# A two-layer encoder on eight cores: a lead array for the first input, softmax statistics turned on VectorE in 32x32 blocks, query quarters swapped by DMA, low rows on VectorE, the residual added by transposes

## The chip, the cores and the metric

The kernel runs on all 8 NeuronCores of one Trainium2 chip (two dies of four cores). Each core computes 128 of the 1024 tokens and nothing is exchanged between cores. The time of a run is that of its slowest core, in device microseconds. TensorE is written PE, VectorE DVE, ScalarE ACT, GpSimd POOL, SyncE SP (which only issues DMAs here).

## The reference, cut to what matters

```python
for i in range(2):
    if i == 0:                                  # differential attention
        h = rms_norm(x, attn_norm_g)
        q, k, v = split(h @ w_qkv)              # 8 heads, each two halves of 64; rotary on q and k
        p = softmax(q k^T)                      # per head, two maps over 1024 keys
        o = (p[0] - lam * p[1]) @ v             # then rms_norm over 128, times w_o
        x = x + o
    else:                                       # gated short convolution
        x = x + (b * dwconv3(c * u, conv_w)) @ w_out     # b, c, u = split(rms_norm(x) @ w_in)
    u = dwconv3(rms_norm(x) @ w_up, conv_w) + conv_b     # conv FFN, d_ff 2816
    x = x + (silu(gate) * val) @ w_down
return rms_norm(x, final_norm_g)
```

D is 1024, the sequence 1024, everything float32. A core works on its 128 tokens and 3 more on each side (W = 134 columns).

## The kernel before, in words

The program is written by hand: each engine has its own list of instructions in a fixed order, and semaphores tie them together. Activations stand with features on partitions (8 tiles `kt` of 128).

**Start.** The core needs keys and values for all 1024 tokens. The input `Xr` (8 tiles of 512 KB) and the key weights `Wkr` of the first two heads land in pieces, SP issuing some and ACT others. Products at full precision are made of three products in the faster format fp32r: ACT rounds to a high part (`XGh` at line 818, `Wkh` at 821 and 826, `Wvh` at 794), DVE subtracts it for a low part (`XGl` 1023, `Wkl` 1030 and 1036, `Wvl` 340). PE first runs 22 products on `ones` (line 572), then `first_k` for heads 0 and 1 (line 438, 96 products of 512 columns), then `project_v` (line 497). ACT squares the input tiles, DVE adds them up (line 1057), and PE sums over partitions (line 583) and, for a factor per token on partitions (`rcol`), once more in 8 products of 2 columns (line 588). DVE then computes the rotary tables (lines 1067 to 1093). PE projects the queries (line 602, 128 instructions); their weights `wq` come by DMA (line 392) into `Xr`, whose tiles must have been summed first. DVE rotates: for a key head it multiplies a copy by cosines and a copy with swapped quarters (made by 4 DMAs from `rot0` to `rot1`, line 368) by sines (lines 1100 to 1105); for queries it reads PSUM with shifted partitions (lines 1115 to 1121, 18 instructions).

**Heads.** For each head h PE computes scores (line 524), and between them, by the list `STEPS`, runs the key projection of head h+2 (48 products) and one tile of value projection (24 products). Three small steps of softmax stand at fixed places in this list, and PE executes in order, so what comes behind a small step waits with it: "T" (line 531) transposes the column maxima, "M" (line 538) spreads the maximum over partitions, "D" (line 545) sums exponentials by a product with `ones`. DVE folds the scores (lines 1141 to 1145), reduces (1152), subtracts the maximum (1155), rotates keys of head h+1, folds the exponentials, splits key weights (1041), takes the reciprocal (1174), weighs (1176, 1178).

**Rest.** After the output projection the two FFNs (line 689 up, 668 down) and the convolution stream their weights through a ring of 13 slots. In the last FFN the down product is done by rows (lines 726 to 728): each row tile `f` of w_down is split by ACT into `row_hi` (line 971), and the low part `row_lo` (line 347) is made by POOL for f = 0 to 12 and by DVE for f = 13 to 21. The residual `XO` is added into the same PSUM banks by products with the identity (line 745).

## Time and profile before

| | |
|---|---|
| median of 3 runs | 563.51 us (562.86 to 563.7) |
| the profiled execution | 564.24 us; its slowest core 0: span 562.4 us |
| spans of the other cores | 558.6 to 561.4 us |
| PE busy on core 0 | 552.1 us (98%), DVE 340.4 (61%), ACT 206.9 (37%), POOL 52.5 (9%) |
| mean granted clock of core 0 | 0.996 |

The span is measured from the first to the last instruction of a core; the time of the run is 1.8 us more. "Busy" of PE means that a matmul is in flight, so overlapping ones count once. All times below are of this one execution, of core 0 where no other is named, counted from the start of its span.

### The profile page before, as it was taken

Reading aid. Unit: us, or ns where it says so; the run is one execution under the profiler, and the core shown is the slowest. Engines: PE = TensorE matmul, PEld = TensorE weight load, DVE = VectorE, ACT = ScalarE, POOL = GpSimd, SP = SyncE. Lnnn points to the kernel's source line nnn. Section 1 sums busy time; section 2 is a strip of 40 time slices with the busy share of each in tenths; the row PEclk is TensorE's granted clock in tenths of the full one; section 3 lists DMA queues with packets and bytes.
Section 4 is the critical chain, followed back from the end, with each engine's and each line's share of the span. In section 5 each row is a group of like instructions: output and inputs, shape, how many; then the busy total and the mean of one; then the engine's idle time right before and its main releaser. Section 6 shows DMA issues by size and latency. Waiting matters only on the chain.

```text
span 562.4 us, 9605 instructions; the slowest of 8 cores (558.6 to 562.4 us)
## 1 busy us (share of the span) xinstructions
PE 552.1 (98%) x3970; PEld 504.1 (90%) x3970; DVE 340.4 (61%) x614; ACT 206.9 (37%) x359; POOL 52.5 (9%) x65
## 2 busy tenths in 40 slices
PE   8899999999999999999999999999999999999986
PEld 7688978888898888899999999999999999999874
DVE  3678887889889678642455554000433165588893
ACT  4873423334351423333533333001001264444591
POOL 0000000000000000004000000111000300155550
PEclk9899999999999999999999999999999999999999
DMA  8978501121630113069999999999999999644660
GB/s 224 309 175 253 123 0 35 42 75 38 186 76 1 39 37 113 0 183 311 336 337 340 343 336 334 311 345 340 325 337 337 339 299 284 219 150 152 189 223 37
DMA packets 20715, 114.36 MB, mean 203 GB/s; under 512 B 2624, under 2 KB 4288, under 8 KB 11456
## 3 DMA queue, kind: packets, MB, share of 16 engines
q1 hardware_dynamic: 19808, 111.92, 62.8%
q10 hardware_dynamic: 864, 1.84, 1.0%
q8 instruction: 31, 0.51, 0.4%
q14 instruction: 12, 0.10, 0.1%
HBM read 109.03 MB, written 0.52 MB: 195 GB/s over the span
## 4 chain that ended last, share of the span: by engine, by line
PE 75%; DVE 10%; ACT 5%; DMA 5%; issue 2%; POOL 1%; SPq 0%; POOLq 0%; ACTq 0%; DVEq 0%
PE PS L689 30%; PE PS L438 12%; PE PS L497 11%; PE PS L668 10%; DVE T L1229 4%; PE PS L557 3%; PE PS L625 3%; DMA rot<-rot 3%; PE PS L524 3%; DMA Xr<-x 2%; DVE Xr L1057 2%; ACT XGh L818 1%; DVE Kb L1118 1%; POOL row_lo L347 1%; ACT Xr L798 1%
## 5 line engine op out<-in xcount | busy, mean ns | idle before, releaser
L689 PE MATMUL PS<-XG,ring 128*128 128x134 f32 (+2 forms) x1792 | 203.6, 275 | 0.0
L689 PEld LDWEIGHTS PS<-XG,ring 128*128 128x128 f32 x1792 | 203.1, 190 | 0.0
L1229 DVE SCALAR_TENSOR_TENSOR T<-raw,par,T 128x132 f32<-128x132 f32 (+1 forms) x176 | 68.8, 438 | 10.3 <-ACT T L951 7.6
L951 ACT ACTIVATE T<-raw,par 128x132 f32<-128x132 f32 (+1 forms) x88 | 41.8, 491 | 47.6 <-DVE raw L1217 47.6
L1217 DVE TENSOR_TENSOR raw<-PS,Rm 128x134 f32<-128x134 f32 (+1 forms) x88 | 24.5, 291 | 57.2 <-PE PS L689 42.5
L668 PE MATMUL PS<-H,ring 128*128 128x132 f32 (+1 forms) x480 | 54.2, 276 | 0.0
L668 PEld LDWEIGHTS PS<-H,ring 128*128 128x128 f32 x480 | 54.0, 190 | 0.0
L497 PE MATMUL PS<-Wvh,XGh 128*128 128x512 f32 x128 | 52.4, 409 | 0.0
L497 PE MATMUL PS<-Wvl,XGh 128*128 128x512 f32 x128 | 50.0, 391 | 0.0
L497 PE MATMUL PS<-Wvh,XGl 128*128 128x512 f32 x128 | 50.0, 391 | 0.0
L438 PE MATMUL PS<-XGh,Wkh 128*128 128x512 f32 x128 | 44.3, 407 | 2.0 <-ACT XGh L818 1.8
L438 PE MATMUL PS<-XGl,Wkh 128*128 128x512 f32 x128 | 43.2, 399 | 0.5 <-DVE XGl L1023 0.5
L438 PE MATMUL PS<-XGh,Wkl 128*128 128x512 f32 x128 | 42.8, 395 | 0.0
L1198 DVE TENSOR_TENSOR XO<-PS,XO 128x134 f32<-128x134 f32 (+2 forms) x24 | 7.0, 296 | 52.2 <-PE PS L668 45.2
L347 POOL TENSOR_TENSOR row_lo<-ring,row_hi 128x1024 fp32r<-128x1024 f32 x13 | 31.8, 2454 | 59.8 <-ACT row_hi L971 59.8
L1293 POOL TENSOR_TENSOR acc<-XO 128x134 f32<-128x134 f32 (+2 forms) x3 | 1.2, 408 | 384.7 <-DVE XO L1198 384.7
L867 ACT ACTIVATE Sc<-Sc 128x2144 f32<-128x2144 f32 x8 | 16.0, 2000 | 44.0 <-DVE Sc L1155 44.0
L438 PEld LDWEIGHTS PS<-XGh,Wkh 128*128 128x128 f32 x128 | 24.4, 191 | 8.4 <-issue 2.7
L438 PEld LDWEIGHTS PS<-XGl,Wkh 128*128 128x128 f32 x128 | 24.3, 190 | 6.7 <-DVE XGl L1023 1.5
L438 PEld LDWEIGHTS PS<-XGh,Wkl 128*128 128x128 f32 x128 | 24.4, 191 | 5.3 <-DVE Wkl L1036 0.2
L861 ACT ACTIVATE Sc<-PS 128x804 f32<-128x804 f32 (+1 forms) x24 | 16.7, 768 | 33.7 <-PE PS L524 33.7
L932 ACT ACTIVATE XG<-XO,par 128x134 f32<-128x134 f32 (+2 forms) x24 | 9.5, 404 | 53.0 <-DVE XO L1198 52.8
(131 smaller groups left out, 728.1 us busy)
## 6 DMA issues: line engine op xcount, KB each, us to landing
ring<-up SPq DMA_DIRECT2D x44, 1024.0 KB, 23.0
ring<-cin SPq DMA_DIRECT2D x8, 1536.0 KB, 37.2
ring<-down SPq DMA_DIRECT2D x8, 1408.0 KB, 28.8
ring<-rows SPq DMA_DIRECT2D x22, 512.0 KB, 4.4
Wvr<-wv SPq DMA_DIRECT2D x4, 1024.0 KB, 14.7
rot<-rot SPq DMA_DIRECT2D x32, 128.0 KB, 2.3
Wkr<-wk SPq DMA_DIRECT2D x6, 512.0 KB, 4.0
ring<-wo SPq DMA_DIRECT2D x2, 1536.0 KB, 9.1
```

The costliest lines, as they stand in the source:

```text
L347: eng.tensor_tensor(row_lo[sl][:, :], ring[sl][:, 0:D], row_hi[sl][:, :].bitcast(F32), ALU.subtract).then_inc(made, 1)
L438: return pe.matmul(bank((2 if h == 0 else 0) + half), w[h % 2][:, kt * P:(kt + 1) * P], x[:, kt, half * HALF:(half + 1) * HALF], start=kt ...
L497: ins = pe.matmul(v_ps(b, t), x[:, kt, c], w[:, kt, :], start=kt == 0 and w is Wvh and x is XGh, stop=kt == KT - 1 and x is XGl)
L524: ins = pe.matmul(scores_ps(b, t1 - t0)[:, c, (t - t0) * W:(t - t0 + 1) * W], Kb[h % 2][rows, t * P:(t + 1) * P], Q[rows, h, :], start=Tru ...
L557: ins = pe.matmul(av_ps(h), V[:, t, h * VD:(h + 1) * VD], A[:, h % 4, t, :], start=t == 0, stop=t == TT - 1)
L625: ins = pe.matmul(dense_ps(0, m), ring[u % SLOTS][:, c:c + P], YQ[:, kt, :], start=kt == 0, stop=kt == KT - 1)
L668: ins = pe.matmul(dense_ps(s, m), ring[u % SLOTS][:, c:c + P], src(kt), start=kt == 0, stop=kt == n_in - 1)
L689: ins = pe.matmul(bank(b)[:, 0:W - 2 * s], ring[u % SLOTS][:, c:c + P], XG[:, kt, own(s)], start=kt == 0, stop=kt == KT - 1)
L861: act.activation(Sc[h % 2][:, t0:t1, :].rearrange("p t (c n) -> p c t n", c=2), scores_ps(b, t1 - t0).rearrange("p c (t n) -> p c t n", n= ...
L951: act.activation(T[p % 2][kind][:, 0:n - 2], raw[p % 2][kind][:, 1:n - 1], ACT.Identity, bias=ffn_col(l, p, kind, 3), scale=ffn_col(l, p, ...
L1217: dve.tensor_tensor(raw[p % 2][kind][:, 0:n], bank(2 + 2 * (p % 3) + kind)[:, 0:n], Rm[:, own(s)], ALU.mult).then_inc(raw_made, 1)
L1229: dve.scalar_tensor_tensor(out=t, in0=raw[p % 2][kind][:, off:off + n - 2], scalar=ffn_col(l, p, kind, c), in1=t, op0=ALU.mult, op1=ALU.ad ...
```

## The change

1. **Lead array.** The first weights of both key heads, the gains and the first input tile stand side by side in one new array `lead`; its first part (776 columns, 397 KB) is one DMA, and the rest of `x` and `wk` is reordered, `wk` in three pieces instead of two. DVE instead of ACT rounds the first key weights. PE's opening products are 5 on `ones` in float32 and 18 in fp32r (9 of 134 columns, 9 of 268). DVE's additions of squares stand partly ahead of the value weights' splitting.
2. **Token factors.** `rcol` is made by 8 transposes of the finished factor (32 partitions each) in place of 8 products and a second logarithm and exponential. PE does this after the third value tile; ACT evacuates the first value tiles after the tables of sines.
3. **Queries.** ACT copies the query groups from PSUM to SBUF (3 copies), SP swaps their quarters with 4 DMAs per group, and DVE needs 3 instructions per group instead of 6. The swap of key head 0 is issued ahead of the query weights. The order on DVE is k0, q0, k1, q1, q2.
4. **Softmax.** DVE turns the folded row (padded to 288 columns) in nine 32x32 blocks, reduces each block, PE gathers over the four 32-partition groups by one product of 36 columns (maximum, "M") or 9 columns (sum, "D") with a constant 0/1 matrix, DVE finishes on 9 columns (maximum over four, or the reciprocal) and turns the result back in a second block transpose that spreads it. "T" is gone.
5. **Low rows** are all made by DVE: f = 0 to 9 in the FFN's loop, the others behind it.
6. **Residual.** The 8 products with the identity carry `is_transpose=True`.

```diff
+SQ = 32
+BLOCKS = (N2 + SQ - 1) // SQ
+NB = BLOCKS * SQ
+QUADS = P // SQ
...
-PE_WARM = 22
+ROWS_FROM = FT - SLOTS + 2
+PE_WARM = 5
+PE_WARM_R = 9
...
+        lead = at("lead", [P, N_LEAD], o_s - 4 * L_X)
+        lead_wk = [lead[:, c:c + WK_FIRST] for c in (L_WK, 0)]
...
+            sp.dma_start(lead[:, L_GAIN:L_X + HALF], lead_in[:, L_GAIN:L_X + HALF]).then_inc(lead_landed, 16)
+            sp.dma_start(lead[:, 0:L_GAIN], lead_in[:, 0:L_GAIN]).then_inc(wk_first_landed, 16)
+            sp.dma_start(Xr[:, 1, HALF:S], x_in[1, :, HALF:S]).then_inc(x_landed[1][1], 16)
+            for h in range(2):
+                load_wk_part(h, slice(WK_FIRST, WK_MID), wk_mid_landed[h])
+            load_x(3)
+            for h in range(2):
+                load_wk_part(h, slice(WK_MID, D), wk_landed[h])
+            for kt in range(5, KT):
+                load_x(kt)
             sp.dma_start(par[:, 0:C_FFN], params_in[:, 0:C_FFN]).then_inc(gains_in, 16)
-            load_wk_part(0, slice(0, WK_FIRST), wk_first_landed[0])
-            load_wk_part(1, slice(0, WK_FIRST), wk_first_landed[1])
-            load_wk_part(0, slice(WK_FIRST, D), wk_landed[0])
-            load_wk_part(1, slice(WK_FIRST, D), wk_landed[1])
-            for kt in range(3, KT):
-                load_x(kt)
...
+            swap_k(0)
             for i, (h0, h1) in enumerate(Q_GROUPS[0:2]):
                 sp.wait_ge(sq_added, (5, 7)[i])
                 sp.dma_start(Xr[:, 2 + h0:2 + h1, :], wq_in[:, h0:h1, :]).then_inc(wq_landed[i], 16)
+            def swap_q(g):
+                n = min(3, HEADS - 3 * g)
+                sp.wait_ge(q_copied, g + 1)
+                for q in range(4):
+                    o, i = slice(32 * q, 32 * q + 32), slice(32 * (q ^ 1), 32 * (q ^ 1) + 32)
+                    sp.dma_start(q_turned(g)[o, :], Q[i, 3 * g:3 * g + n, :].rearrange("p h n -> p (h n)")
+                                 ).then_inc(q_swapped[g], 16)
             for h in range(HEADS):
+                if h == 1:
+                    swap_q(0)
+                elif h == 2:
+                    swap_q(1)
+                    swap_q(2)
                 if h == 5:
                     sp.wait_ge(v_proj, TT)
                     load_wv(1)
                 if h + 2 < HEADS:
                     load_wk(h + 2)
-                swap_k(h)
+                if h:
+                    swap_k(h)
...
                     if n == 2:
                         pe.wait_ge(k_copied, 1)
                     elif n == 3:
-                        pe.wait_ge(ln_done, 2)
+                        pe.wait_ge(rcol_made, 1)
...
-            def turn_max(h):
...
-            def spread_sum(h):
-                pe.wait_ge(expsum_made, h + 1)
-                pe.matmul(bank(6, N2), ones[:, :], expsum[:, :], start=True, stop=True).then_inc(sum_spread, 1)
+            def gather_max(h):
+                pe.wait_ge(max_placed, h + 1)
+                pe.matmul(bank(6, QUADS * BLOCKS), lanes, placed[:, :], start=True, stop=True
+                          ).then_inc(max_gathered, 1)
+            def gather_sum(h):
+                pe.wait_ge(part_made, 2 * h + 2)
+                pe.matmul(bank(7, BLOCKS), lanes, part[:, :], start=True, stop=True).then_inc(sum_gathered, 1)
...
+            pe.wait_ge(const_set, 2)
+            for n in (W, N2):
+                for _ in range(PE_WARM_R):
+                    pe.matmul(bank(7, n), ones_r[:, 0:P], ones_r[:, 0:n], start=True, stop=True)
...
-            project_v(0, 2, range(0, 4))
+            project_v(0, 2, range(0, 2))
             pe.wait_ge(sq_added, KT - 1)
             for half in range(2):
                 ins = pe.matmul(bank(6 + half), ones[:, :], acc_all[:, half * HALF:(half + 1) * HALF],
                                 start=True, stop=True)
             ins.then_inc(sums_done, 1)
-            pe.wait_ge(k_copied, 1)
+            project_v(0, 2, range(2, KT))
+            pe.wait_ge(r_made, 1)
             for t in range(TT):
-                ins = pe.matmul(bank(3)[:, 2 * t:2 * t + 2], acc_all[:, t * P:(t + 1) * P],
-                                ones[:, 0:2], start=True, stop=True)
-            ins.then_inc(sums_done, 1)
-            project_v(0, 2, range(4, KT))
+                ins = pe.transpose(bank(3)[:, t * SQ:(t + 1) * SQ], R_all[0:SQ, t * P:(t + 1) * P],
+                                   ident[0:SQ, 0:SQ])
+            ins.then_inc(rcol_turned, 1)
...
                             pe.matmul(bank(kt // 4)[:, kt % 4 * P:(kt % 4 + 1) * P], XO[:, kt, own(3)], ident,
-                                      start=False, stop=False)
+                                      start=False, stop=False, is_transpose=True)
...
+            def copy_q(g):
+                n = min(3, HEADS - 3 * g)
+                act.wait_ge(q_proj, 3 * g + n)
+                act.activation(Q[:, 3 * g:3 * g + n, :], bank(Q_BANK[g], n * W).rearrange("p (h n) -> p h n", h=n),
+                               ACT.Copy).then_inc(q_copied, 1)
...
+            act.wait_ge(rcol_turned, 1)
+            act.activation(rcol[:, :], bank(3)[:, 0:TT * SQ].rearrange("p (t n) -> p t n", n=SQ)[:, :, 0], ACT.Copy
+                           ).then_inc(rcol_made, 1)
+            act.wait_ge(rcol_made, 1)
+            evacuate_v(0, 0)
             evacuate_v(0, 1)
+            copy_q(0)
             swap_k(1)
             split_wk(2)
-            for t in range(2, V_FIRST):
-                evacuate_v(0, t)
+            copy_q(1)
+            evacuate_v(0, 2)
+            copy_q(2)
+            evacuate_v(0, 3)
...
+            add_squares(1)
+            split_wv(dve, 0, 0)
+            add_squares(2)
+            split_wv(dve, 0, 1)
+            for kt in range(3, KT):
+                add_squares(kt)
...
-                src = bank(Q_BANK[g], n * W).rearrange("p (h n) -> p h n", h=n)
-                a, b = (Kb[1][:, o:o + n * W].rearrange("p (h n) -> p h n", h=n) for o in (0, HALF))
+                q = Q[:, 3 * g:3 * g + n, :]
+                turned_q = q_turned(g).rearrange("p (h n) -> p h n", h=n)
                 cosine, sine = (t[:, 0:W].rearrange("p (a n) -> p a n", a=1).to_broadcast([P, n, W])
                                 for t in (cos_r, sin_r))
-                dve.wait_ge(q_proj, 3 * g + n)
-                dve.tensor_tensor(a, src, cosine, ALU.mult).then_inc(q_part, 1)
-                for q in range(4):
-                    o, i = slice(32 * q, 32 * q + 32), slice(32 * (q ^ 1), 32 * (q ^ 1) + 32)
-                    ins = dve.tensor_tensor(b[o], src[i], sine[o], ALU.mult)
-                ins.then_inc(q_part, 1)
+                dve.wait_ge(q_swapped[g], 64)
+                dve.tensor_tensor(turned_q, turned_q, sine, ALU.mult).then_inc(q_part, 1)
+                dve.tensor_tensor(q, q, cosine, ALU.mult).then_inc(q_part, 1)
                 dve.wait_ge(q_part, 2 * g + 2)
-                dve.tensor_tensor(Q[:, 3 * g:3 * g + n, :], a, b, ALU.add).then_inc(q_made, 1)
-                dve.wait_ge(q_made, g + 1)
+                dve.tensor_tensor(q, q, turned_q, ALU.add).then_inc(q_made, 1)
...
+            def turn_and_reduce(count, col, op):
+                dve.wait_ge(col_made, count)
+                dve.transpose(turned[:, :], col[:, :]).then_inc(col_turned, 1)
+                dve.wait_ge(col_turned, count)
+                dve.tensor_reduce(part[:, :], turned[:, :].rearrange("p (j n) -> p j n", n=SQ), axis=AX_X, op=op
+                                  ).then_inc(part_made, 1)
+            def spread_stat(count):
+                dve.wait_ge(stat_made, count)
+                dve.transpose(row[:, :].rearrange("p (j n) -> p j n", n=SQ),
+                              stat[:, :].rearrange("p (j a) -> p j a", a=1).to_broadcast([P, BLOCKS, SQ])
+                              ).then_inc(row_made, 1)
+                dve.wait_ge(row_made, count)
...
-                fold(colmax[:, 0:N2], ALU.max, 0).then_inc(max_made, 1)
-                dve.wait_ge(max_turned, h + 1)
-                wait(dve, max_spread, h)
-                dve.tensor_reduce(mx[0:MAX_ROWS, :], bank(6)[0:MAX_ROWS, 0:3 * P].rearrange("p (c n) -> p c n", c=3),
-                                  axis=AX_X, op=ALU.max).then_inc(mx_made, 1)
-                dve.wait_ge(max_spread, h + 1)
-                dve.tensor_tensor(s[:, :, :], s[:, :, :], over_tiles(bank(7, N2)), ALU.subtract).then_inc(shifted, 1)
+                fold(colmax[:, 0:N2], ALU.max, 0).then_inc(col_made, 1)
+                turn_and_reduce(2 * h + 1, colmax, ALU.max)
+                dve.wait_ge(part_made, 2 * h + 1)
+                dve.tensor_tensor(placed[:, :].rearrange("p (g j) -> p g j", g=QUADS),
+                                  part[:, :].rearrange("p (a j) -> p a j", a=1).to_broadcast([P, QUADS, BLOCKS]),
+                                  con[:, C_QUAD:C_QUAD + QUADS].rearrange("p (g a) -> p g a", a=1
+                                                                          ).to_broadcast([P, QUADS, BLOCKS]),
+                                  ALU.mult).then_inc(max_placed, 1)
+                dve.wait_ge(max_gathered, h + 1)
+                dve.tensor_reduce(stat[:, :], bank(6, QUADS * BLOCKS).rearrange("p (g j) -> p j g", g=QUADS),
+                                  axis=AX_X, op=ALU.max).then_inc(stat_made, 1)
+                spread_stat(2 * h + 1)
+                dve.tensor_tensor(s[:, :, :], s[:, :, :], over_tiles(row[:, 0:N2]), ALU.subtract).then_inc(shifted, 1)
                 if 0 < h < HEADS - 1:
                     rotate_k(h + 1)
                 dve.wait_ge(exp_made, h + 1)
-                fold(expsum[:, :], ALU.add, 1).then_inc(expsum_made, 1)
+                fold(expsum[:, 0:N2], ALU.add, 1).then_inc(col_made, 1)
+                turn_and_reduce(2 * h + 2, expsum, ALU.add)
                 if h + 3 < HEADS:
                     split_wk(h + 3)
                 if h == 4:
             def weigh(h):
                 s = Sc[h % 2]
-                dve.wait_ge(sum_spread, h + 1)
-                dve.reciprocal(coef[:, :], bank(6, N2)).then_inc(coef_made, 1)
-                dve.wait_ge(coef_made, h + 1)
-                dve.tensor_tensor(s[:, :, :], s[:, :, :], over_tiles(coef[:, :]), ALU.mult).then_inc(weighted, 1)
+                dve.wait_ge(sum_gathered, h + 1)
+                dve.reciprocal(stat[:, :], bank(7, BLOCKS)).then_inc(stat_made, 1)
+                spread_stat(2 * h + 2)
+                dve.tensor_tensor(s[:, :, :], s[:, :, :], over_tiles(row[:, 0:N2]), ALU.mult).then_inc(weighted, 1)
...
             rotate_k(0)
-            for g in range(3):
-                rotate_q(g)
+            rotate_q(0)
             rotate_k(1)
+            rotate_q(1)
+            rotate_q(2)
+            dve.wait_ge(q_made, 3)
+            dve.memset(colmax[:, N2:NB], 0.0)
+            dve.memset(expsum[:, N2:NB], 1.0)
...
+                    if l and p > ROWS_FROM:
+                        low_rows(dve, p - 1 - ROWS_FROM)
...
-            for f in range(ROWS_POOL, FT):
-                low_rows(dve, f, rows_lo_dve)
+            for f in range(FT - 1 - ROWS_FROM, FT):
+                low_rows(dve, f)
...
-            for f in range(ROWS_POOL):
-                low_rows(pool, f, rows_lo_pool)
```

**PE in a head.** These are PE's rows around the two maximum steps of a head before the change; `Wvh` and `XGh` are value products, line 531 is "T" and line 538 "M":

```order
L497 MATMUL PS<-Wvh,XGl 128x512
L531 MATMUL PS<-con,colmax 90x128 x3
L497 MATMUL PS<-Wvh,XGh 128x512
L497 MATMUL PS<-Wvl,XGh 128x512
L497 MATMUL PS<-Wvh,XGl 128x512
L538 MATMUL PS<-con,mx 128x90 x3
L497 MATMUL PS<-Wvh,XGh 128x512
L497 MATMUL PS<-Wvl,XGh 128x512
```

and these are the same place now, where line 582 is the gathering product:

```order
L549 MATMUL PS<-Wvh,XGl 128x512
L582 MATMUL PS<-placed,con 128x36
L549 MATMUL PS<-Wvh,XGh 128x512
L549 MATMUL PS<-Wvl,XGh 128x512
L549 MATMUL PS<-Wvh,XGl 128x512
```

The first small step is gone, and one product of 36 columns stands where "M" stood. "D" is a product of 9 columns (line 587) where one of 268 stood, and stands six key products later.

**DVE in a head.** From the fold of the scores to the subtraction and the key rotation, before:

```order
L1141 TENSOR_TENSOR A<-Sc_109 128x1072
L1143 TENSOR_TENSOR A<-A 128x536
L1145 TENSOR_TENSOR colmax<-A 128x268
L1152 TENSOR_REDUCE mx<-PS 90x3
L1155 TENSOR_TENSOR Sc_109<-Sc_109,PS 128x2144
L1100 TENSOR_TENSOR Kb_66<-rot_64,table_61 128x1024
```

and now (`small` holds the folded and turned rows, `part` and `stat` are 9 columns wide):

```order
L1228 TENSOR_TENSOR small<-A 128x268
L1206 STREAM_TRANSPOSE small<-small 128x288
L1208 TENSOR_REDUCE part<-small 128x9
L1235 TENSOR_TENSOR placed<-part,con 128x36
L1241 TENSOR_REDUCE stat<-PS 128x9
L1213 STREAM_TRANSPOSE small<-stat 128x288
L1244 TENSOR_TENSOR Sc_110<-Sc_110,small 128x2144
```

One reduction of 384 columns became two transposes, two reductions and a multiplication. On the sum's side (in the diff) one transpose and one reduction are added ahead of the key weights' splitting, and the reciprocal of 268 columns is one of 9 columns followed by a transpose.

**SP's queue** at the query weights, before:

```order
L389 DMA par<-params 128x377
L392 DMA Xr<-wq 128x4096
L392 DMA Xr<-wq 128x2048
L354 DMA Wkr_58<-wk 128x1024
L368 DMA rot_65<-rot_64 32x1024 x4
L354 DMA Wkr_59<-wk 128x1024
L368 DMA rot_65<-rot_64 32x1024 x4
```

and now (`rot_66<-rot_65` are the key swaps, `small<-Q` the query swaps):

```order
L421 DMA par<-params 128x377
L396 DMA rot_66<-rot_65 32x1024 x4
L425 DMA Xr<-wq 128x4096
L425 DMA Xr<-wq 128x2048
L382 DMA Wkr_58<-wk 128x1024
L431 DMA small<-Q 32x402 x4
L382 DMA Wkr_59<-wk 128x1024
L396 DMA rot_66<-rot_65 32x1024 x4
L431 DMA small<-Q 32x402 x4
L431 DMA small<-Q 32x268 x4
```

The four swaps of key head 0 stand ahead of the two transfers of query weights, and 12 swaps of query quarters are new, one group ahead of the swaps of key head 1 and two behind them.

## Rows read from the trace of the kernel before

**Rows 1.** Waits of TensorE over the whole span, core 0: total us, times, longest.

```profile
PE PS L438 <- ACT XGh L818: 1.8, 1, 1.8
```

**Rows 2.** Line 497 up to 50 us, core 0, then core 3: ns, first and last start.

```profile
L497 PE MATMUL PS<-Wvh,XGh x20: 389/389/389, 35.3 to 48.2; 128*128 128x512 f32 x20
...
L497 PE MATMUL PS<-Wvh,XGh x22: 389/389/477, 31.7 to 49.5; 128*128 128x512 f32 x22
```

**Rows 3.** A window: busy PE, PEld, DVE, ACT, POOL, PEclk, DMA share, GB/s.

```profile
19.00:20.00 1.00, 1.00 (x4) 0.81 (x4) 1.00 (x2) 1.00 (x3) 0.00 (x0) 0.50 0.62 213
```

**Rows 4.** Tile Wvr up to 50 us, core 0: durations in ns, starts, landing.

```profile
L373 SPq DMA_DIRECT2D Wvr<-wv x2: 437/512/586, 7.0 to 7.4; - x2
...
L340 DVE TENSOR_TENSOR Wvl<-Wvr,Wvh x2: 2292/2292/2293, 30.6 to 33.3; 128x2048 fp32r<-128x2048 f32 x2
...
DMA to landing us min/median/max: 19.6/21.1/22.5
```

**Rows 5.** Line 392, the two large query weight transfers, core 0, then core 4.

```profile
L392 SPq DMA_DIRECT2D Xr<-wq x2: 328/328/328, 42.1 to 44.8; - x2
...
DMA to landing us min/median/max: 9.8/11.3/12.8
...
DMA to landing us min/median/max: 11.7/11.9/12.0
```

**Rows 6.** Timeline of PE: start, busy us, instruction, count.

```profile
50.59 1.84 PE L588 MATMUL PS<-ones,Xr 128*128 128x2 f32 x16
...
55.13 11.17 PE L602 MATMUL PS<-YQ,Xr 128*128 128x134 f32 x96
...
75.36 2.10 PE L524 MATMUL PS<-Q,Kb 64*128 64x134 f32 x32
```

**Rows 7.** Timeline of ACT and of SP's queue: start, us, count.

```profile
38.36 1.02 ACT L806 ACTIVATE rot<-PS 128x1024 f32<-128x1024 f32 x1
...
45.63 2.54 SPq L368 DMA_DIRECT2D rot<-rot  x4
```

**Rows 8.** The page's DMA issues: count, KB each, us to landing.

```profile
rot<-rot SPq DMA_DIRECT2D x32, 128.0 KB, 2.3
```

**Rows 9.** The chain that ended last, on PE, head 2: start, us.

```profile
121.93 0.33 PE PS L531 x3
...
122.96 0.39 PE PS L538 x3
...
132.27 0.45 PE PS L545 x2
```

**Rows 10.** Timeline of DVE, heads 1 and 2: start, busy us, idle before.

```profile
109.36 1.27 DVE L1141 TENSOR_TENSOR A<-Sc 128x1072 f32<-128x1072 f32 x1
...
122.30 0.55 DVE L1152 TENSOR_REDUCE mx<-PS 90x3 f32<-90x384 f32 x1 [1.13 <-PE PS L531]
...
123.39 2.39 DVE L1155 TENSOR_TENSOR Sc<-Sc,PS 128x2144 f32<-128x2144 f32 x1 [0.54 <-PE PS L538]
...
129.29 1.27 DVE L1141 TENSOR_TENSOR A<-Sc 128x1072 f32<-128x1072 f32 x1
...
132.83 1.83 DVE L1174 RECIPROCAL coef<-PS 128x268 f32<-128x268 f32 x1
```

**Rows 11.** Groups of DVE by form, 75 to 256 us: busy, mean ns, idle.

```profile
L1145 DVE TENSOR_TENSOR colmax<-A 128x268 f32<-128x268 f32 x8 | 3.5, 438 | 0.3
...
L1041 DVE TENSOR_TENSOR Wkl<-Wkr,Wkh 128x1024 fp32r<-128x1024 f32 x6 | 7.3, 1220 | 0.0
```

**Rows 12.** Timeline of PE in the last matrix product.

```profile
524.64 1.95 PE L745 MATMUL PS<-con,XO 128*128 128x128 f32 x16
...
543.21 0.47 PE L726 MATMUL PS<-row_hi,Hh 128*128 128x512 f32 x1 [1.41 <-POOL row_lo L347]
```

**Rows 13.** Timeline of DVE in the second FFN: without, and with, GpSimd at work.

```profile
488.14 1.33 DVE L1229 SCALAR_TENSOR_TENSOR T<-raw,par,T 128x128 f32<-128x128 f32 x4
...
522.01 2.90 DVE L1229 SCALAR_TENSOR_TENSOR T<-raw,par,T 128x128 f32<-128x128 f32 x4 [0.71 <-ACT T L951]
```

231 lines of the change are left out of this document (125 added, 106 removed).

## The prediction, made before the changed kernel ran

> **What bounds the kernel now.** I read the page first. PE is busy 98% of the span of the slowest core, DVE 61%, ACT 37%, so time can only come from three places: work taken off PE, a wait of PE, or a stretch in which PE's clock is low. The view of waits shows that PE waits little: its longest wait is 1.8 us for the rounding of the third input tile [rows 1], and the next one, 1.41 us near the end, is for POOL's `row_lo` [rows 12]. The clock is at its upper level (2.4 GHz) nearly everywhere; on core 0 a stretch behind the 1.8 us wait runs at 0.50, which is the lower level of 1.2 GHz [rows 3]. Then I compared cores. Core 0 starts its first value product at 35.3 us and core 3 at 31.7 [rows 2], and their spans are 562.4 and 558.6 us: nearly the whole spread between cores arises before that point. What comes later is one long list of PE work.
>
> But DVE is close behind PE in the heads. From fold to fold a head takes 129.29 - 109.36 = 19.93 us, and DVE idles only 1.13 us for "T" and 0.54 us for "M" in it [rows 10]. Whoever lightens PE there finds DVE next.
>
> **Start, up to the first value product.** The lead array brings the first product forward, the reordering feeds the next tiles. It cannot bring the value products forward without limit, because the value weights come in the same order as before, behind the same number of bytes: the second half was issued at 7.4 us and landed 22.5 us later [rows 4], at 29.9. ACT's rounding of it I take at 1.9 us (an estimate, a little under the 2.3 us of DVE's split [rows 4], which reads two inputs), and PE needs it 12 products after its first value product; one product is (48.2 - 35.3) / 57 = 0.226 us, since every third is listed [rows 2], so 2.7 us. So the first value product stands at 29.9 + 1.9 + 2.3 - 2.7 = 31.4 us at the earliest, against 35.3 on core 0. Whether the changed opening products leave a gap at the lower clock matters little here: the 96 key products take 96 x 0.226 = 21.7 us, and starting between 7 and 9 us (my estimate) they end at 29 to 31.
>
> **From there to the scores of head 0.** On core 0 the queries begin at 55.1 us [rows 6], 19.8 us after the first value product. The 16 instructions for `rcol` take 1.84 us busy and 1.70 start to start [rows 6]; 8 transposes limited by the same weight load take half, so 0.85 less. PE is then ready at 31.4 + 19.0 = 50.4. The query weights are not: they were issued at 42.1 and landed 9.8 us later [rows 5], at 51.9, with 3 us to spare. Now the four swaps of key head 0 stand ahead of them on SP. Those wait for ACT's copy, which ends at 39.4, and take 2.5 us to issue [rows 7]; so the query weights are issued at 41.9 as before, though the additions they also need are done earlier. With 9.8 us on core 0 and 11.7 on core 4 [rows 5] they land between 51.7 and 53.6. The slowest core decides, so I take 52.6: a new wait of 2.2 us on PE, which eats much of the gain. Behind it, on PE, stand all query products and value tile 3.
>
> The last query group ends 128 x 0.116 = 14.9 us later (11.17 us for 96 instructions [rows 6]), at 67.5. Then comes a chain that was DVE's alone: ACT's copy (0.5), four issues (2.5 us for four, so the last begins after 1.9 [rows 7]), landing 2.3 us behind it [rows 8], and three DVE instructions of 0.44 [rows 11], in all 6.0 us: 73.6. PE gets to the scores 75.36 - 55.13 = 20.2 us after the first query product [rows 6], at 72.8. So it waits 0.8 us more, and head 0 starts at 73.6 instead of 75.4: **-1.8 us**. The rotation itself is shorter on DVE by some 5 us (18 instructions become 9); that is not on PE's path, and it is what makes room for the transfers' latency.
>
> **The heads.** "T", "M" and "D" cost PE 0.33 + 0.39 + 0.45 = 1.17 us [rows 9]. The gathering products have 36 and 9 columns but load the full weights: the 16 instructions of 2 columns took 0.106 us each [rows 6], two of them make 0.21, and with 0.09 for the switch from fp32r and back I take 0.30 each. PE saves 0.57 us per head: 19.9 becomes 19.35.
>
> DVE in a head: 19.93 less the waits 1.13 and 0.54, the reduction 0.55 and the reciprocal 1.83 [rows 10] leaves 15.9. Added are four block transposes and two reductions of 288 columns. Neither kind of transpose is in this trace. The nearest row is a two-input operation on 268 columns at 0.44 [rows 11], so I take 0.46 each, 2.76 in all; below, an instruction with one input could take 0.3, above, twice the row, 0.9. Three short ones (multiplication, reduction of 36 columns, reciprocal of 9) cost some 0.2 each, and the way to PE and back 0.5, since 0.54 is what DVE waits for "M" [rows 10]. The sum is 15.9 + 2.8 + 0.55 + 0.5 = 19.7 us. That is 0.35 more than PE needs. So in heads 1 to 3, which rotate keys and split key weights on DVE, DVE becomes the bound and PE gets only about 0.2 us each; heads 4 to 7 have value products of the attention or lack the splitting, and PE keeps the full 0.57. Head 0 has no rotation and gains fully, and its first fold no longer starts late. Together 5 x 0.57 + 3 x 0.2, and 0.2 for the fold: **-3.7 us**.
>
> The Trainium skill, page Vector Engine (DVE) Microarchitecture Reference, section 3.8, says that the 32x32 transpose is pipelined at one element per cycle and lane. With the 0.96 GHz of the page VectorE: DVE Perf Modes 288 columns would then take an estimated 0.30 us; DVE's head would be 19.1, PE would stay the bound, and the total would come out 1.1 us lower.
>
> **Last FFN.** On DVE one step of the loop gains a `row_lo`, same shape as the 1.22 us split [rows 11]. But the four multiply-adds that took 1.33 us alone took 2.90 with POOL at work [rows 13], so DVE's step gets shorter by 1.57 - 1.22 = 0.35 on balance, and PE did not wait for the longer step. Behind the loop DVE makes 12 low rows of 1.22 us, and PE needs 6 x 0.226 = 1.36 us per tile and starts with those made long before. So the wait of 1.41 us and its wake-up go [rows 12]: **-1.6 us**. If PE did wait for DVE in the loop, the 10 steps that carry a low row would have to lose 0.16 us each to undo this.
>
> **Residual.** 16 instructions, 1.95 us busy and 1.70 start to start [rows 12], become 8 of the same weight load: **-0.85 us**. Below, nothing (if the mode changed no pass), above 1.3.
>
> **Sum.** -1.8 - 3.7 - 1.6 - 0.85 = -8.0 us on the profiled execution: span 554.4, run 556.2 instead of 564.2. That execution lies 0.7 above the median of the runs shown, so the forecast is **555.5 us**. A difference under 0.2% (1.1 us) is about what measurement cannot tell from none.
>
> **Rivals.** (1) The transfers come in time and the transposes are cheap: no 2.2 and 0.8 us of waits, DVE below PE (-1.1): 551.5 us. For it speaks core 3, which is early everywhere; against it the landing times of the query weights [rows 5], 0.16. (2) DVE is a harder bound: 0.6 us for each transpose and reduction adds 0.8 us to heads 1 to 3, and some to heads 5 and 6: 559 us, 0.12. (3) The start fails: data are late on one core, PE idles before or within the key products, and a stretch at 0.50 [rows 3] costs 1.5 to 2 us beyond the slack: 557.5 us, 0.10. (4) The other side: the block transposes are dear, twice the 0.46 us. Each head that is bound by DVE (six of them) then takes 1.84 us more, 11 us in all: 566.5 us. From 0.8 us per transpose on the change is no gain. Nothing in the trace shows such a price, and nothing excludes it: 0.04. (5) The gains are there but each is returned at the next wait, at the queries and in the heads, and only tail and residual remain with losses elsewhere: within 1.1 us, 0.03. (6) PE's clock falls behind the two groups of 8 transposes. The heads before hold 3 + 3 of them each [rows 9], 48 in all, and the mean granted clock of core 0 is 0.996 with them; if it fell to 0.50 [rows 3] twice, for some 3 us each, 3 us are lost: 558.5 us, 0.03. By the Trainium skill, TensorE: Matmul & The Clock Gate, part 4, transposes do not count as busy in the same way, and this is the case in which that would bite.
>
> **Chances.** Forecast 0.52, the others as given. Faster 0.52 + 0.16 + 0.12 + 0.10 + 0.03 = 0.93, same 0.03, slower 0.04. The range goes from rival 1 at 551.5 to a little past rival 2, 560.
>
> **What would show it.** First value product between 31 and 32 us on all cores. PE waiting at the first query product for `wq`, some 2 us, and before the scores of head 0 for DVE's `Q`. Heads 1 to 3 of 19.7 us with PE waiting under 0.5 us at the gathering product for `placed`; later heads without key rotation 0.57 shorter than before. `STREAM_TRANSPOSE` at 0.4 to 0.5 us, the multiply-adds of the last FFN near 1.3 us for four, and no wait among the row products. The prediction is wrong if PE waits for something I hold to be early (the key weights' middle part, the rows of w_down), or if a transpose costs over 0.6 us.

## The result, and the profile after

In the first comparison the changed kernel took 557.33 us (median of 6 runs) beside 563.61 us of the kernel before; the ratio is 0.989, with a 95% interval of 0.987 to 0.991. A second comparison gave 557.03 beside 563.48 us, ratio 0.989 (0.988 to 0.990). So 6.3 us went, where 8.0 were forecast.

The cores' spans come first. The lines are of the changed kernel's profiled execution, 557.36 us long.

```profile
core 0: 555.3 us, clock 1.000
...
core 2: 555.4 us, clock 0.999
core 3: 552.6 us, clock 1.000
...
core 7: 552.5 us, clock 1.000
```

The forecast was made against core 0 of the kernel before, the slowest of its execution. The start varies by core, so I read all eight cores of both executions at the same points of TensorE's list (the first start on the line in question). The table is worked out from the timelines; "mean" and "max" are over the eight cores, in us.

| | before | after |
|---|---|---|
| first value product, mean (max) | 33.1 (35.3) | 32.8 (34.0) |
| first query product, mean | 53.0 | 52.3 |
| scores of head 0, mean (max) | 73.3 (75.4) | 73.2 (74.6) |
| head 0's period (scores to scores), mean | 20.16 | 19.18 |
| scores of head 1 to scores of head 7, mean | 126.75 | 124.59 |
| scores of head 7 to the first row product, mean | 300.85 | 300.22 |
| first row product to the end, mean | 39.32 | 36.86 |

The last four rows differ between the cores of one execution by at most 0.4 us, except head 0's period before (19.92 to 21.12). Their differences sum to -0.98 - 2.16 - 0.63 - 2.46 = -6.2 us, which is the measured gain. The start to head 0's scores gives nothing on average, though the new opening is plainly there: the first key product starts at 7.5 us on average instead of 8.6.

The waits of TensorE on core 2, the slowest of the changed kernel (total us, times, longest), answer to [rows 1]:

```profile
PE PS L485 <- ACT XGh L864: 3.1, 2, 2.1
PE PS L549 <- DVE Wvl L368: 1.3, 2, 0.9
PE PS L614 <- DVE ones L1075: 1.1, 1, 1.1
PE PS L576 <- DVE Q L1191: 1.0, 1, 1.0
PE PS L582 <- DVE placed L1235: 0.6, 2, 0.3
```

There is no wait for `wq` (line 649), which I had forecast at 2.2 us, and none for `row_lo`. The key products wait longer for the rounded input than before (3.1 us in all against 1.8, each on its slowest core). New are the wait for `Wvl` ahead of the value products and the one for `Q`. Here are the first value products (line 549, first and last start up to 50 us) on cores 0, 2 and 7, which answer to [rows 2]:

```profile
L549 PE MATMUL PS<-Wvh,XGh x20: 388/389/792, 34.0 to 49.4; 128*128 128x512 f32 x20
...
L549 PE MATMUL PS<-Wvh,XGh x21: 389/389/792, 33.5 to 49.6; 128*128 128x512 f32 x21
...
L549 PE MATMUL PS<-Wvh,XGh x24: 389/389/792, 31.5 to 49.6; 128*128 128x512 f32 x24
```

Core 7 stands at my floor of 31.4 us, core 0 and core 2 do not. ScalarE's timeline on core 2 says why (start, busy us, idle before):

```profile
18.20 1.35 ACT L870 ACTIVATE Wkh<-Wkr 128x512 fp32r<-128x512 f32 x2 [0.96 <-DMA Wkr<-wk]
...
27.21 1.99 ACT L842 ACTIVATE Xr<-Xr 128x1024 f32<-128x1024 f32 x2
29.11 1.90 ACT L838 ACTIVATE Wvh<-Wvr 128x2048 fp32r<-128x2048 f32 x1
30.91 1.04 ACT L842 ACTIVATE Xr<-Xr 128x1024 f32<-128x1024 f32 x1
31.86 1.90 ACT L838 ACTIVATE Wvh<-Wvr 128x2048 fp32r<-128x2048 f32 x1
```

From the last piece of key weights on, ScalarE has no gap. The value weights had landed when it reached them; three squares (lines 842) stand ahead of and between the two roundings. On all eight cores the first value product follows the start of that key rounding by 15.1 to 15.4 us (34.02 - 18.82 on core 0, 33.48 - 18.20 on core 2, 31.49 - 16.41 on core 7): the start looks like the landing of a key piece plus a fixed list on ScalarE.

Ahead of head 0's scores, VectorE on core 2, then TensorE:

```profile
64.24 0.58 DVE L1191 TENSOR_TENSOR Q<-Q,small 128x402 f32<-128x402 f32 x1
64.73 1.22 DVE L1174 TENSOR_TENSOR Kb<-rot,table 128x1024 f32<-128x1024 f32 x1
69.06 1.23 DVE L1176 TENSOR_TENSOR rot<-rot,table 128x1024 f32<-128x1024 f32 x1 [3.11 <-DMA rot<-rot]
...
73.94 0.44 DVE L1191 TENSOR_TENSOR Q<-Q,small 128x268 f32<-128x268 f32 x1
```

```profile
74.43 0.84 PE L576 MATMUL PS<-Q,Kb 64*128 64x134 f32 x10 [1.03 <-DVE Q L1191]
```

The second and third query group stand behind key head 1 on VectorE, which waits 3.11 us for its swap. TensorE waits 1.03 us (0.2 to 1.1 by core).

The new instructions of the heads, VectorE by form, 75 to 256 us (busy us, mean ns, idle before), beside [rows 11]:

```profile
L1213 DVE STREAM_TRANSPOSE small<-stat 128x288 f32<-128x288 f32 x16 | 7.7, 479 | 0.6
L1206 DVE STREAM_TRANSPOSE small<-small 128x288 f32<-128x288 f32 x16 | 7.7, 478 | 0.5
...
L1208 DVE TENSOR_REDUCE part<-small 128x9 f32<-128x288 f32 x16 | 7.3, 454 | 0.6
...
L1264 DVE RECIPROCAL stat<-PS 128x9 f32<-128x9 f32 x8 | 1.7, 217 | 1.7 <-PE PS L587 1.6
L1241 DVE TENSOR_REDUCE stat<-PS 128x9 f32<-128x36 f32 x8 | 1.6, 198 | 4.0 <-PE PS L582 4.0
```

Last, the residual on TensorE (start, busy, count), where the 16 instructions of [rows 12] stood, and VectorE's step in the last feed-forward stage, which answers to [rows 13]:

```profile
519.87 1.03 PE L789 MATMUL PS<-con,XO 128*128 128x128 f32 x8
520.66 0.47 PE L773 MATMUL PS<-row_hi,Hh 128*128 128x512 f32 x1
```

```profile
490.11 0.29 DVE L1311 TENSOR_TENSOR raw<-PS,Rm 128x130 f32<-128x130 f32 x1 [0.30 <-PE PS L736]
...
490.52 1.33 DVE L1323 SCALAR_TENSOR_TENSOR T<-raw,par,T 128x128 f32<-128x128 f32 x4
491.76 0.28 DVE L1334 TENSOR_TENSOR Hl<-H,Hh 128x128 fp32r<-128x128 f32 x1
491.96 1.22 DVE L375 TENSOR_TENSOR row_lo<-ring,row_hi 128x1024 fp32r<-128x1024 f32 x1
```

The four multiply-adds are at 1.33 us again, the low row takes 1.22 us, and VectorE still idles 0.30 us for TensorE in each step.

### The profile page after: what moved, and what is told of

Same layout as the page of the kernel before. It is cut to its first block, busy times and chain, and to the rows that moved or that the text cites. A ratio compares the mean times of both kernels' runs of the same rounds, so it can differ in the third digit from the quotient of the medians.

```text
span 555.3 us, 9538 instructions; the slowest of 8 cores (552.5 to 555.4 us)
## 1 busy us (share of the span) xinstructions
PE 544.6 (98%) x3906; PEld 497.3 (90%) x3906; DVE 337.9 (61%) x682; ACT 210.1 (38%) x361; POOL 20.6 (4%) x52
## 4 chain that ended last, share of the span: by engine, by line
PE 83%; DVE 8%; DMA 3%; ACT 3%; issue 2%; SPq 1%; DVEq 0%; ACTq 0%
PE PS L736 36%; PE PS L549 13%; PE PS L715 10%; PE PS L485 8%; PE PS L599 3%; PE PS L672 3%; DMA Wkr<-wk 3%; PE PS L576 2%; PE PS L775 2%; PE PS L774 2%; PE PS L773 2%; PE PS L649 1%; ACT XGh L864 1%; DVE Sc L1266 1%; DVE A L1224 1%
## 5 line engine op out<-in xcount | busy, mean ns | idle before, releaser
L1323 DVE SCALAR_TENSOR_TENSOR T<-raw,par,T 128x132 f32<-128x132 f32 (+1 forms) x176 | 53.9, 349 | 5.3 <-ACT T L1012 1.6
L549 PEld LDWEIGHTS PS<-Wvh,XGh 128*128 128x128 f32 x128 | 24.1, 188 | 6.8 <-issue 1.5
L375 DVE TENSOR_TENSOR row_lo<-ring,row_hi 128x1024 fp32r<-128x1024 f32 x22 | 26.6, 1222 | 4.1 <-ACT row_hi L1030 4.0
L549 PEld LDWEIGHTS PS<-Wvh,XGl 128*128 128x128 f32 x128 | 24.0, 188 | 5.3
```

The source lines that it names most:

```text
L375: dve.tensor_tensor(row_lo[sl][:, :], ring[sl][:, 0:D], row_hi[sl][:, :].bitcast(F32), ALU.subtract).then_inc(rows_lo, 1)
L549: ins = pe.matmul(v_ps(b, t), x[:, kt, c], w[:, kt, :], start=kt == 0 and w is Wvh and x is XGh, stop=kt == KT - 1 and x is XGl)
L1323: dve.scalar_tensor_tensor(out=t, in0=raw[p % 2][kind][:, off:off + n - 2], scalar=ffn_col(l, p, kind, c), in1=t, op0=ALU.mult, op1=ALU.ad ...
```

## The experiments

**Each later part undone in the changed kernel.** `old_stats` takes the transposes T, M, the 268-column D and the step lists back from the kernel before:

```diff
-                turn_and_reduce(2 * h + 1, colmax, ALU.max)
...
+                dve.wait_ge(col_turned, h + 1)
+                dve.tensor_reduce(mx[0:MAX_ROWS, :], bank(6)[0:MAX_ROWS, 0:3 * P]...
```

> The changed kernel with the softmax statistics of before (three TensorE transposes T, three M, the 268-column D, no 32x32 transposes on VectorE) and the step lists of before; start, queries, low rows and residual stay changed. Theory: the 3.8 us that lie between head 0's scores and the end of head 7 (187.0 us after, 190.9 before) come from the statistics alone. So this stretch is 190.9 us again (190.5 to 191.2), PE's head period goes from 19.4 to about 20.0 us, PE's wait for VectorE's placed column in heads 1 to 3 is gone, and the time is 557.3 + 3.8 = 561.1 us. Rival: part of the 3.8 us came from the new start (data, clock and buffers that stand otherwise when the heads begin); then the stretch stays under 189 us and the time under 559.5 us.

Measured 560.74 us beside 563.02, ratio 0.9957 (0.9945 to 0.9969), 3.4 us above the 557.3 of the first comparison. Head 0's period is 19.90, head 1 to head 7 126.72, head 7 to the rows 300.83 us: the last two are as before within 0.03 us, and the three are together 3.5 us above the changed kernel. So 3.5 of the heads' 3.8 us come from the statistics. The rest is head 0's period, 20.16 us before and 19.90 here, which the new start and rotation give: for 0.26 us the rival holds. (The changed kernel was not timed in the same comparison as `old_stats`, `pool_rows` and `plain_residual`, so the stretches are the firmer measure.)

`pool_rows` puts the first 13 low rows back on POOL, `plain_residual` drops the transpose mode of the residual:

```diff
+            for f in range(ROWS_POOL):
+                low_rows(pool, f, rows_lo_pool)
```

```diff
-                                      start=False, stop=False, is_transpose=True)
+                                      start=False, stop=False)
```

> The changed kernel with the first 13 low rows of the last down projection back on POOL. Theory: the one wait of PE for POOL's low rows (1.4 us in the kernel before) comes back, the stretch from the first row product to the end goes from 37.0 to 38.4 us, VectorE's multiply-adds in the last feed-forward stage are lengthened again beside POOL's subtractions, and the time is 558.7 us (558.3 to 559.1). Rival: PE runs into something else there (a weight landing, h_lo), so that the low rows' place costs nothing: 557.3 us and the stretch at 37.0 us.

> The changed kernel with the eight residual products as plain fp32 matmuls again, not as transposes. Theory: start to start of the eight goes from 0.79 to 1.70 us and all of it is on TensorE's path, as nothing is waited for behind it: the stretch from the first row product to the end is 37.0 + 0.9 = 37.9 us, the time 558.2 us. Rival: PE waits behind them for h_lo, rows or the end on ScalarE, and takes it up: 37.0 to 37.2 us, 557.4 us.

`pool_rows`: 559.62 us, ratio 0.9938 (0.9926 to 0.9950), so 2.3 us above 557.3, not 1.4; first row product to the end 39.40 us instead of 36.86, so 2.5 us. `plain_residual`: 558.44 us, ratio 0.9916 (0.9903 to 0.9929), 1.1 us above; the stretch is 37.76, so 0.9 us. Yet with both undone (`start_only`, below) the stretch is 39.37 us, no longer than with `pool_rows` alone. TensorE's waits there on the slowest core of `pool_rows`, then of `start_only`:

```profile
PE PS L775 <- POOL row_lo L377: 2.1, 2, 1.7
```

```profile
PE PS L789 <- POOL row_lo L381: 1.4, 1, 1.4
```

POOL's low rows come at a fixed time: the last one ends 19.8 to 19.9 us after the first row product on every core of both runs. Where TensorE arrives 0.9 us sooner because of the short residual, it waits 0.7 us longer. So the residual is worth 0.9 us only once the low rows have left POOL, and the low rows 1.6 us with the plain residual (39.37 - 37.76) but 2.5 us with the short one. And POOL's subtractions slowed VectorE's four multiply-adds again; they did so throughout the last stage, with no wait of TensorE in it:

```profile
516.55 2.37 POOL L377 TENSOR_TENSOR row_lo<-ring,row_hi 128x1024 fp32r<-128x1024 f32 x1 [2.04 <-ACT row_hi L1035]
```

```profile
516.96 2.90 DVE L1328 SCALAR_TENSOR_TENSOR T<-raw,par,T 128x128 f32<-128x128 f32 x4 [0.71 <-ACT T L1017]
```

**The start alone, and all but the start.** `start_only` is the changed kernel with the three undoings above together; `old_start` is the kernel before with only those three parts of the change in it, so input order, sums and `rotate_q` are the old ones.

> The changed kernel with statistics, low rows and residual of before: only the start and the queries' rotation are new. Theory (parts add up): head 0's scores begin at 74.4 us as in the changed kernel, 0.9 us earlier than before, the heads take 190.9 us, the tail 39.2 us, and the time is 0.9 us below before: 562.7 us, ratio 0.998 to 0.999. Rival: the parts lean on each other (the earlier start meets the second weights' landings, or the low rows' POOL wait takes the gain in), and the time is that of before within 0.3 us or above it.

> The kernel before with only the later parts of the change: 32x32 transposes for the statistics, low rows on VectorE, residual by transposes. Input order, opening products, sums and the queries' rotation are those of before. Theory (the start is worth nothing): over the eight cores of one execution head 0's scores begin at 73.3 us on average with either start (before 71.8 to 75.4, after 71.7 to 74.6), so this kernel has the changed kernel's time, 557.3 us within 0.5 us; heads 143.8 us from head 0's scores to head 7's, tail 36.9 us. Rival (as forecast, the start is worth 0.9 to 1.8 us): 558.2 to 559.1 us.

`start_only` took 563.07 us beside 563.02, ratio 1.0003 (0.9993 to 1.0014). Alone, the new start is worth nothing that can be measured. Head 0's scores stand at 73.10 us on average, with a maximum of 75.59. On the core of that maximum, core 7, the clock fell behind a wait for the rounded input, as it had on core 0 before [rows 3]. Its waits, and a window (busy PE, PEld, DVE, ACT, POOL, granted clock, DMA share, GB/s):

```profile
PE PS L491 <- ACT XGh L883: 1.8, 1, 1.8
```

```profile
17.00:20.00 3.00, 2.77 (x8) 2.20 (x8) 2.83 (x5) 2.49 (x5) 0.00 (x0) 0.55 1.04 360
20.00:22.00 2.00, 2.00 (x9) 1.60 (x8) 2.00 (x4) 2.00 (x3) 0.00 (x0) 0.82 0.96 311
```

At 0.55 most of that window lies on the lower level of 1.2 GHz. The DMA engines' busy share is 0.96 to 1.04 in it, so the transfers fill them; that bandwidth and not order makes the tile late is an inference, not shown. Of seven executions with the new start, three hold one core with such a fall, four hold none. Of three with the old start, `before` holds two such cores (core 0, and core 4 from 10.8 us on), `old_start` one (core 6, from 11.2 us on) and `old_start_2` none.

`old_start` first ran on a chip whose granted clock was some 0.8 in the feed-forward stages, as did `v_first`, `q_before_k1` and a repeat of the changed kernel; the times of these four are left out, and only what lies ahead of head 7 is read. In `old_start` head 0's scores stood at 72.34 us on average, and head 0's period was 19.70 us (19.22 to 19.95). I ran it again beside the changed kernel:

> The changed kernel unchanged, once more, for its time beside the others on this chip: ratio to before 0.988 to 0.990, 557 us where before is 563.3. Head 0's scores between 71.5 and 75.6 us by core, 73.1 on average, heads 143.8 us from head 0's scores to head 7's, tail 36.9 us.

> Again the kernel before with only the later parts of the change (statistics, low rows, residual); start and queries are those of before. Theory (the start is worth nothing): head 0's scores at 72.3 to 73.3 us on average over the cores, the time that of the changed kernel within 0.5 us, ratio to before 0.988 to 0.990. Rival (as forecast, the start is worth 0.9 to 1.8 us): 0.9 to 1.8 us above the changed kernel, ratio 0.991 to 0.993.

The changed kernel took 557.03 us, `old_start_2` 558.05, ratios to before 0.9888 (0.9876 to 0.9901) and 0.9909 (0.9897 to 0.9922): the new start is worth 1.0 us beside the later parts, at the limit of what the two intervals tell apart. Neither theory said where it lies. Head 0's scores are not earlier with it (72.56 us on average in `old_start_2`, 72.67 in the changed kernel); but head 0's period is 20.11 us on average instead of 19.17, and 20.7 to 21.0 on four of the eight cores. TensorE's waits on one of them, core 3, from 60 to 223 us, and VectorE ahead of it:

```profile
PE PS L535 <- DVE placed L1157: 2.2, 3, 1.6
```

```profile
60.11 1.22 DVE L1093 TENSOR_TENSOR rot<-rot,table 128x1024 f32<-128x1024 f32 x1 [1.17 <-DMA rot<-rot]
...
70.22 1.77 DVE L1109 TENSOR_TENSOR Kb<-PS,table 32x268 f32<-32x268 f32 x4
...
74.96 1.23 DVE L1096 TENSOR_TENSOR Kb<-Kb,rot 128x1024 f32<-128x1024 f32 x1
...
77.43 1.27 DVE L1146 TENSOR_TENSOR A<-Sc 128x1072 f32<-128x1072 f32 x1
```

With the old rotation VectorE has three query groups and then key head 1 to do, and head 0's first fold waits behind them. But that list alone is not too long. Cores 0, 5 and 6 of the same execution do the same work, and head 0's period is 19.20 us there. The other five idle 0.54 to 1.93 us for the swap of key head 0 (the first of the lines above), and only they have a longer period, 19.85 us or more. `old_start` shows the same, smaller: 19.22 us on the one core without this idle, 19.63 to 19.95 with it. What goes with it is the swap's place in SP's queue. Time from issue to landing, `old_start_2` core 3 (behind the query weights), then the changed kernel's core 2 (ahead of them):

```profile
DMA to landing us min/median/max: 12.3/12.6/13.6
```

```profile
DMA to landing us min/median/max: 2.3/2.3/2.3
```

So what the change won at the start shows one head later. Two of its parts can have won it, the early swap of key head 0 and the work taken off VectorE. No run undoes one of them alone, so their shares are not shown.

**The orders.** Two changes of order aimed at the two new waits: in `v_first` ScalarE rounds the value weights ahead of three squares (and VectorE makes their second low part ahead of a sum of squares, not shown in the diff); in `q_before_k1` the second and third query group go ahead of key head 1.

```diff
             for kt in range(4, KT):
                 round_x(kt)
-                square(kt - 4)
-            square(KT - 4)
+                if kt < KT - 1:
+                    square(kt - 4)
             round_wv(0, 0)
-            square(KT - 3)
+            square(KT - 5)
             round_wv(0, 1)
```

```diff
             rotate_q(0)
-            rotate_k(1)
             rotate_q(1)
             rotate_q(2)
+            rotate_k(1)
```

> The changed kernel with ScalarE's two value-weight roundings ahead of three of the squares, and VectorE's second split ahead of a sum of squares. Theory: the first value product waits for ScalarE's serial list (15.3 us from the last key piece to it in every core), not for the landing of the value weights. With 1.9 us of squares taken out ahead of the first rounding the list is shorter, and the first value product begins as soon as the key products are done: 0.4 to 1.1 us earlier on the cores that wait for VectorE's split today (idle 0.4 to 1.5 us), nothing on the others; the second wait of 0.35 us goes too. Time 556.3 to 556.9 us, 0.4 to 1.0 below the changed kernel. Rival: the landing of the value weights, as the prediction had it, or the end of the key products bounds it: the interval from the last key piece stays 15.0 us or more and the time stays 557.3 us. Second rival: the squares come late, the sums or the query weights behind them land late, and PE waits there instead: same or slower.

> The changed kernel with the second and third query group swapped and rotated ahead of key head 1 (on ScalarE, SyncE and VectorE). Theory: PE's wait ahead of head 0's scores (0.2 to 1.1 us, 1.0 on the slowest core) is for VectorE, which stands 3.1 us at key head 1's swap; the wait goes, the scores follow the fourth value product at once, and the time falls by 0.5 to 1.0 us, to 556.3 to 556.8 us. Rival: key head 1's rotation now stands ahead of head 0's statistics on VectorE and gives it back: head 0's period goes from 19.2 to 20 us, time 557.3 us.

Both ran on that chip with the low clock. In `v_first` ScalarE begins the first value rounding 9.0 us after the last key piece on core 7 (25.41 - 16.44 us) where the changed kernel took 10.7 (27.12 - 16.41), and VectorE is done in time on all cores but one; still the first value product is at 31.13 us there and at 32.73 on average, because now the 96 key products end last. From the first value product to the first query product it takes 19.0 us on average instead of 19.5, head 0's scores stand at 72.58 us on average. Against 72.97 over the 56 cores of the seven executions with the new start that is 0.4 us, but those seven differ among each other by more (72.67 to 73.24). Two cores waited 1.1 and 0.2 us for `wq`, as the second rival had it. So the theory held for ScalarE's list and for the second wait, but ScalarE was only just the last, and a gain is not shown.

In `q_before_k1` the clock was at 0.81 from 25 us on on six cores. Cores 2 and 3 still had it in full at head 0, and there the rival came true. This is TensorE's wait on core 3, from 60 to 100 us:

```profile
PE PS L581 <- DVE placed L1234: 4.6, 1, 4.6
```

The clock then stood at 0.50 from 81.6 to 88.4 us, and head 0's period was 26.7 us instead of 19.2 (29.3 on core 2).

`orders` has both changes of order:

> The changed kernel with two orders altered: value-weight roundings ahead of three squares (and the second split ahead of a sum of squares), and the second and third query group ahead of key head 1. Theory: from the first value product to the queries 18.8 us instead of 19.5, and PE's wait ahead of head 0's scores is gone; head 0's scores stand at 72.0 us on average instead of 73.1, head 0's period stays 19.2 us, time 1.0 us below the changed kernel. Rival: key head 1's rotation, now behind the queries, delays head 0's statistics on VectorE and its period becomes 19.7 us or more; or the landings alone decide: no difference to the changed kernel.

From the first value product to the queries it takes 18.8 us on three cores, as the theory had it. On the other five TensorE waits 0.2 to 3.2 us for the query weights, the wait that I had forecast for the change itself; on core 1:

```profile
PE PS L648 <- DMA Xr<-wq: 1.3, 1, 1.3
```

Head 0's scores stand at 72.82 us on average, not at 72.0. Head 0's period came out at 26.7 us on core 0 and 26.5 on core 1, where the clock is full elsewhere. Core 0, waits of TensorE from 66 to 98 us, VectorE, and windows with the granted clock:

```profile
PE PS L581 <- DVE placed L1233: 4.4, 1, 4.4
```

```profile
74.44 1.23 DVE L1174 TENSOR_TENSOR rot<-rot,table 128x1024 f32<-128x1024 f32 x1 [2.79 <-DMA rot<-rot]
...
78.28 1.27 DVE L1222 TENSOR_TENSOR A<-Sc 128x1072 f32<-128x1072 f32 x1
```

```profile
75.00:79.00 4.00, 2.68 (x12) 1.88 (x10) 3.86 (x7) 0.00 (x0) 0.00 (x0) 1.00 0.00 0
79.00:83.00 4.00, 0.94 (x3) 0.93 (x4) 3.06 (x8) 0.00 (x0) 0.00 (x0) 0.82 0.00 0
83.00:87.00 4.00, 4.00 (x11) 3.05 (x10) 2.84 (x2) 1.10 (x1) 0.00 (x0) 0.50 0.00 0
```

The rival was right, and dearer than I had it. The wait ahead of the scores is gone, but the swap that VectorE waits for now stands ahead of head 0's fold: TensorE waits 4.4 us, and its clock falls to 0.50 towards the end of the wait and stays there for 6.9 us (81.5 to 88.4 us). Wait and clock cost 7.5 us in place of the 1.0 us gained. `q_before_k1` shows that the order of the queries alone does this. The order of the change, with key head 1 between the query groups, hides that swap better.

On the other six cores worse followed: the clock came back to 1.00 for 3 to 6 us and then stood at 0.81 from 93 to 95 us until 255 to 258 us, so that the kernel took 582 us. In each of its seven executions two to six cores have a mean granted clock below 0.95. Of the 37 executions of the four other kernels timed beside it (`before`, the changed kernel, `old_start_2`, `more_dve`), one has such cores. So the long low stretch came with this order; that the wait in head 0 sets it off is likely but not shown.

**More work on VectorE.** `more_dve` adds two 32x32 transposes of 256 columns behind the weighing of each head, 0.44 us each and 0.92 for the pair; their result isn't used.

> The changed kernel with two more 32x32 transposes of 256 columns on VectorE in each head, behind the weighing (0.43 us each, some 0.9 us a head with the wait between them; their result is not used). Theory: VectorE sets the pace only between head 2's scores and head 4's (periods 19.87 and 21.70 us, where PE gained only 0.07 us each), so these two periods grow by 0.9 us each and head 1's by some 0.4; the later ones, where TensorE sets it, grow by nothing. Sum 2.0 to 2.7 us: 559.3 to 559.8 us. Rival 1: VectorE sets the pace nowhere, the 0.07 us is PE's own: all periods stay and the time is 557.3. Rival 2: all heads are near VectorE's limit: 8 times 0.9 us, over 563 us.

Measured 562.64 us beside 563.48, 5.6 us above the changed kernel. The periods of heads 1 to 4 grow by 0.91, 0.94, 0.97 and 0.94 us, that of head 5 by 0.05, of head 6 by 0.83, and the stretch from head 7's scores to the rows by 0.84; head 0's not at all. TensorE's waits, core 1, 74 to 223 us:

```profile
PE PS L583 <- DVE placed L1236: 4.9, 5, 1.3
```

So the second rival (all heads near VectorE's limit) was much nearer than my theory. In heads 2 and 3 VectorE's round sets the pace in the changed kernel already. In heads 1, 4, 6 and 7 it is shorter than TensorE's list by some 0.1 us at most (an estimate from 0.83 to 0.94 us of growth for 0.92 us of work), and what comes on top of that on VectorE is lost in full.

## Why the prediction was right, and where it missed

The time, 557.3 us, lay within the range, and the kernel became faster, as forecast, but it is 1.7 us above the 555.5 forecast. By its steps:

**Start, forecast -1.8 us: the step that failed.** "So the first value product stands at 31.4 us at the earliest, against 35.3 on core 0" took a floor for the value on the slowest core and an outlier for the base. The best cores do reach 31.1 to 31.5 us, but with the old order the best ones reach 31.3 to 31.7 too. The 35.3 us were a wait and a stretch at 0.50 on one core, and such a core turns up with the new start as well. In all, head 0's scores moved by 0.0 us on average and by 0.8 from maximum to maximum. The key products ended at 31.1 to 33.9 us, later than the 29 to 31 taken; on every core but core 3 they waited for ScalarE's rounded input, 0.2 to 3.1 us in all. I also took the landing of the value weights for the limit; it is ScalarE's list, or the end of the key products, whichever is later.

**Query weights, forecast a wait of 2.2 us: it did not come.** On core 2 they were issued at 41.85 us as predicted, and the two transfers landed 10.3 and 11.4 us after their issue, the first at 52.1 us, near the 52.6 taken. But TensorE got there at 53.0 us, and at 52.3 on average, not at 50.4. The mechanism was right all the same: on cores 0, 4 and 6 the weights had landed only 0.1 to 0.3 us before TensorE needed them, and where it came earlier, in `orders`, it waited. On those cores an earlier start would have been returned at this wait.

**Query rotation, 0.8 us of wait before the scores:** the size is right (0.2 to 1.1 us), the cause is another. (The sum itself is 67.5 + 6.0 = 73.5 us, not 73.6.) The chain I summed belongs to the last group's swap; what came last was key head 1's swap on VectorE. The remark that five microseconds saved on VectorE are "not on PE's path" is not borne out. With the old rotation and the late swap of the old order the work on VectorE reaches PE's path, and head 0's period in `old_start_2` is 0.9 us longer. The forecast moved that swap ahead of the query weights and gave it no price; its 0.2 us for head 0's first fold stands beside 0.26 us with the old statistics (20.16 - 19.90), 0.9 us in `old_start_2` and 0.5 us in `old_start` with the new ones.

**Heads, forecast -3.7 us:** measured -0.98 - 2.16 - 0.63 = -3.8 us, of which the statistics are 3.5 us (`old_stats`), and the forecast's price of the transposes (0.46) was near the 0.48 measured. The Trainium skill, page Vector Engine (DVE) Microarchitecture Reference, section 3.8, gives a pipelined rate from which I had estimated 0.30 us; the rows give 0.478 for 288 columns. The 256 columns of `more_dve` took 0.442, and the difference, 0.036 us for 32 columns, agrees with the page's rate (an estimated 0.033). What my estimate lacked is the part that does not grow with the columns, some 0.15 us (an estimate from these two lengths). The distribution among the heads was right in kind: the period fell by 0.5 us in heads 1 and 4 to 6, but by under 0.1 in heads 2 and 3, where TensorE waits for `placed`; I had 0.2 in heads 1 to 3. What I had wrong is how near the others were. I had heads 4 to 7 down as TensorE's; `more_dve` shows that all but head 5 are within some 0.1 us of VectorE's limit as well.

**Last stage, -1.6 and -0.85 us:** both hold (39.37 - 37.76 = 1.6, 37.76 - 36.86 = 0.9), for the order in which I took them, low rows first. Undone alone, the low rows cost 2.5 us; the residual is worth nothing while POOL has them. VectorE's step did not become the limit.

**Rivals.** The clock behind the transposes (rival 6) did not fall: it is 1.00 there on all cores of the changed kernel. Where it fell to 0.50 in the heads, a wait of 2.5 us or more stood ahead of it. The measured time is nearest to rival 3 (the start fails, 557.5 us, 0.10), and its first half is what happened: the input was late, and the start gained nothing. Its second half, a stretch at 0.50, is not in the changed kernel's executions that were read at full clock; it came on single cores of other runs, with the old start and the new.

What stays open: whether an order exists that removes both new waits without the loss in head 0 (`v_first` was timed only on the chip with the low clock); which of the input transfers makes the key piece late on one core and not on another; what the early swap of key head 0 is worth alone (its place in the queue was not changed by itself); and what holds the clock at 0.81 for 160 us in `orders`.
